# Reordered opening, separate PSUM banks for the gate rows, a Silu built from Sigmoid, and one half chunk issued earlier in the heads stage of a two-layer backbone

### What is the reference?

```python
def ada_modulation(cond, w_mod, b_mod):
    return jnp.split(jax.nn.silu(cond) @ w_mod + b_mod, 6, axis=-1)

def modulate(h, shift, scale):
    return h * (1 + scale) + shift

def mlstm_mixer(p_lat, p_ctx, b_gate, norm_g, need_ctx):
    ql, kl, vl, ol, gl = mlstm_inputs(p_lat, b_gate)     # gl: the 16 gate channels
...
def conv_module(u, g, dw, db, ln_g, ln_b):
    a = u * jax.nn.sigmoid(g)
    y = lax.conv_general_dilated(a, dw[:, None, :], ...) + db
...
    yf = ((yf - mu) * lax.rsqrt(var + EPS)).reshape(bsz, n, C_W) * ln_g + ln_b
    return jax.nn.silu(yf).astype(u.dtype)

for layer in range(DEPTH):
    sh1, sc1, g1, sh2, sc2, g2 = ada_modulation(c, w_mod[layer], b_mod[layer])
    px = modulate(rmsnorm(x, norm1_g[layer]), sh1, sc1) @ w_in[layer]
    pc = modulate(rmsnorm(xc, norm1_g[layer]), csh1, csc1) @ w_in[layer]
```

### What does the change do?

Four things are done. In the opening VectorE copies the modulation rows before the first weight split instead of after it, and the next two splits (`low_to(2)`, `low_to(3)`) come just before the low parts of tiles 0 and 4 instead of after them. In layer 0 the gate rows `gi` and `gf` get PSUM banks 3 and 5 and wait only for the gates, no longer for the copies that clear banks 1 and 0. In layer 0 the convolution's Silu, one ScalarE activation with scale and bias, becomes a scale and shift on VectorE, a Sigmoid on ScalarE and a product on VectorE, as layer 1 had it already. In the heads of both layers the first of the two half chunks of step 0 is issued before the second running maximum instead of after it.

```diff
--- before.py
+++ after.py
@@ -553,7 +553,7 @@
         def proj_bank(layer, n):
 
             if layer == 0:
-                return bank[2] if n == 2 else bank[n % 2]
+                return bank[{2: 2, 3: 3, 4: 5}[n]] if 2 <= n <= 4 else bank[n % 2]
             return bank[[2, 3, 4, 5, 0, 1, 6, 7][n] if n < 8 else n % 2]
 
         def head_bank(h):
@@ -715,6 +715,8 @@
                         mod_chunk(layer, EARLY[i[0]])
                     if layer and n < 6:
                         pe.wait_ge(root_ready, norm_no(1, 0) + n - 4)
+                    elif layer == 0 and n <= 6:
+                        pe.wait_ge(proj_ready[0], 2 if n == 5 else 1)
                     elif layer == 0 or n >= 10:
                         pe.wait_ge(proj_ready[layer], n - 1)
                     if kind in ("gi", "gf"):
@@ -803,12 +805,12 @@
                 mod_chunk(layer, CHUNK0 + 3)
 
                 for t in range(2 * MH):
-                    if t % 2:
+                    if t % 2 or t == 0:
                         mod_half_chunk(*head_unit(layer, t, 0))
                     if t < 2 * MH - 1:
                         pe.wait_ge(e_ready[layer], t + 1)
                         running_max(t + 1)
-                    if t % 2 == 0:
+                    if t % 2 == 0 and t:
                         mod_half_chunk(*head_unit(layer, t, 0))
                     mod_half_chunk(*head_unit(layer, t, 1))
                     pe.wait_ge(p_ready[layer], t + 1)
@@ -1279,18 +1281,11 @@
                     sc.wait_ge(cvar_mm, 2 * layer + ct + 1)
                     act_fn(csq[:, ct, lo:hi], bank[5 + ct][:, lo:hi], ACT.Sqrt, bias=eps).then_inc(croot_ready, 1)
 
-            def conv_sigmoid():
-                for ct in range(2):
-                    sc.wait_ge(cnorm_ready, 2 + ct + 1)
-                    act_fn(csq[:, ct, CTX:TOK], acc2[:, ct, CTX:TOK], ACT.Sigmoid).then_inc(csil_ready[1], 1)
-
-            def conv_silu(layer):
+            def conv_sigmoid(layer):
                 lo, hi = cols(layer, False)
                 for ct in range(2):
                     sc.wait_ge(cnorm_ready, 2 * layer + ct + 1)
-                    w = layer * 2 + ct
-                    act_fn(acc2[:, ct, lo:hi], acc2[:, ct, lo:hi], ACT.Silu, bias=vec[:, V_CB + w:V_CB + w + 1],
-                           scale=vec[:, V_CG + w:V_CG + w + 1]).then_inc(csil_ready[layer], 1)
+                    act_fn(csq[:, ct, lo:hi], acc2[:, ct, lo:hi], ACT.Sigmoid).then_inc(csil_ready[layer], 1)
 
             def mixer(layer):
                 lo, hi = cols(layer, False)
@@ -1334,7 +1329,7 @@
                     if layer == 0 and n == variance_at(layer):
                         conv_roots(layer)
                     if layer and (kind, i) == ("o", (0, LTB + 1)):
-                        conv_sigmoid()
+                        conv_sigmoid(layer)
                     if layer and kind == "g":
                         high_to(place["q", layer, 0] + 2)
                     if kind == "gf":
@@ -1359,11 +1354,11 @@
                         act_fn(fab[:, 2 * s:2 * s + 2, ct, :], fab_bank(layer, s, ct)[:, :].rearrange("p (b f) -> p b f", b=2),
                                ACT.Copy).then_inc(fab_ready[layer], 1)
                 if layer == 0:
-                    conv_silu(layer)
+                    conv_sigmoid(layer)
                 if layer == 0:
                     high_to(place["wout", layer, 0] + SPL)
                 for ct in range(2):
-                    sc.wait_ge(csil_ready[layer], 4 if layer else ct + 1)
+                    sc.wait_ge(csil_ready[layer], 4)
                     act_fn(y2[0][:, 2 + ct, lo:hi], acc2[:, ct, lo:hi], ACT.Copy).then_inc(csil_ready[layer], 1)
                 for ct in range(2):
                     sc.wait_ge(fy_mm[layer], ct + 1)
@@ -1649,8 +1644,8 @@
                 dve.wait_ge(root_ready, norm_no(layer, i))
                 link(V.reciprocal(rstd[:, lo:hi], rstd[:, lo:hi]))
                 if layer == 0 and i == 0:
+                    mod_rows(0)
                     low_to(1)
-                    mod_rows(0)
                     mod_cols(0)
                     amplitude(0, 0)
                 dve.wait_ge(amp_ready[layer][i], 1)
@@ -1670,9 +1665,11 @@
                         if k >= 2:
                             dve.wait_ge(hh_ready[layer][i], k - 1)
                     elif k >= 2:
+                        if layer == 0 and i == 0 and k == 2:
+                            low_to(AFTER_TILE[0])
                         low(k - 2)
-                        if layer == 0 and i == 0 and k - 2 in AFTER_TILE:
-                            low_to(AFTER_TILE[k - 2])
+                        if layer == 0 and i == 0 and k == 6:
+                            low_to(AFTER_TILE[4])
                         dve.wait_ge(h_ready[layer][i], k - 1)
                     for s in ss:
                         c = slice(s * 256, (s + 1) * 256)
@@ -1767,17 +1764,16 @@
                     dve.wait_ge(croot_ready, 2 * layer + ct + 1)
                     link(V.reciprocal(csq[:, ct, lo:hi], csq[:, ct, lo:hi]))
                     normed = V.tensor_tensor(acc2[:, ct, lo:hi], acc2[:, ct, lo:hi], csq[:, ct, lo:hi], ALU.mult)
-                    if layer:
-                        link(normed)
-                        w = layer * 2 + ct
-                        normed = V.tensor_scalar(acc2[:, ct, lo:hi], acc2[:, ct, lo:hi], vec[:, V_CG + w:V_CG + w + 1],
-                                                 vec[:, V_CB + w:V_CB + w + 1], ALU.mult, ALU.add)
-                    normed.then_inc(cnorm_ready, 1)
-                if layer:
-                    dve.wait_ge(csil_ready[layer], 2)
-                    for ct in range(2):
-                        V.tensor_tensor(acc2[:, ct, lo:hi], acc2[:, ct, lo:hi], csq[:, ct, lo:hi],
-                                        ALU.mult).then_inc(csil_ready[layer], 1)
+                    link(normed)
+                    w = layer * 2 + ct
+                    V.tensor_scalar(acc2[:, ct, lo:hi], acc2[:, ct, lo:hi], vec[:, V_CG + w:V_CG + w + 1],
+                                    vec[:, V_CB + w:V_CB + w + 1], ALU.mult, ALU.add).then_inc(cnorm_ready, 1)
+                if layer == 0:
+                    low_to(place["o", layer, 1] + SPL)
+                dve.wait_ge(csil_ready[layer], 2)
+                for ct in range(2):
+                    V.tensor_tensor(acc2[:, ct, lo:hi], acc2[:, ct, lo:hi], csq[:, ct, lo:hi],
+                                    ALU.mult).then_inc(csil_ready[layer], 1)
                 low_to(place["o", layer, 1] + SPL)
 
             def mixer_low(layer):
@@ -1786,7 +1782,7 @@
                 if layer == 0:
                     low_to(place["wout", layer, 0] + SPL)
                 for ct in range(2):
-                    dve.wait_ge(csil_ready[layer], 2 * layer + 2 + ct + 1)
+                    dve.wait_ge(csil_ready[layer], 4 + ct + 1)
                     V.tensor_tensor(y2[1][:, 2 + ct, lo:hi], acc2[:, ct, lo:hi], f(y2[0][:, 2 + ct, lo:hi]),
                                     ALU.subtract).then_inc(ycat_ready[layer], 1)
                 for ct in range(2):
```

### Where does the old version spend its time?

One profiled execution on the slowest core, in us unless ns is written; L12 is line 12 of the kernel. 1 busy time (PEld: TensorE's weight loads), 2 busy tenths in 40 slices (PEclk: granted clock), 3 DMA queues, 4 the chain that ended last, 5 costly groups with the idle time before them and its releaser, 6 DMA issues.

```text
span 1709.4 us, 22931 instructions
## 1 busy us (share of the span) xinstructions
PE 1660.6 (97%) x8811; PEld 1360.3 (80%) x8811; DVE 1153.9 (68%) x1266; ACT 904.9 (53%) x893; POOL 6.9 (0%) x11
## 2 busy tenths in 40 slices
PE   5899999999999999999989999999999999999998
PEld 2688757988888999988578888888888888888886
DVE  3785455632222323794558889898989889898987
ACT  3423532422212322554346777777777777677775
POOL 0000000000000000000000000000000000000000
PEclk9899999999999999999999999999999999999999
DMA  9535393233333232243847989898998989899893
GB/s 351 159 99 196 116 346 109 83 114 98 99 99 99 75 99 87 75 148 99 320 166 246 351 311 387 314 385 323 378 395 306 388 311 383 325 379 397 304 389 156
DMA packets 214554, 404.42 MB, mean 237 GB/s; under 512 B 8240, under 2 KB 80216, under 8 KB 214488
## 3 DMA queue, kind: packets, MB, share of 16 engines
q1 hardware_dynamic: 212464, 398.61, 65.4%
q0 software_dynamic: 1008, 3.67, 0.5%
q10 hardware_dynamic: 1016, 1.20, 0.2%
HBM read 401.36 MB, written 2.10 MB: 236 GB/s over the span
## 4 chain that ended last, share of the span: by engine, by line
PE 93%; DVE 3%; ACT 2%; DMA 1%; issue 1%; SPq 0%; DVEq 0%; ACTq 0%
PE bank L1072 19%; PE bank L624 12%; PE bank L625 12%; PE bank L626 12%; PE bank L1121 10%; PE bank L1076 10%; PE bank L1127 5%; PE bank L649 2%; PE bank L794 2%; PE bank L1042 1%; PE bank L777 1%; DMA raw<-in_w_in_dram 1%; PE bank L1023 1%; ACT wH L1193 1%; PE bank L783 1%
## 5 line engine op out<-in xcount | busy, mean ns | idle before, releaser
L2147 DVE TENSOR_TENSOR wL<-raw,wH 128x2048 fp32r<-128x2048 f32 x262 | 594.3, 2287 | 78.2 <-ACT wH L1541 78.0
L1541 ACT ACTIVATE wH<-raw 128x2048 fp32r<-128x2048 f32 x262 | 500.4, 1918 | 147.0 <-PE bank L1076 77.7
L1072 PE MATMUL bank<-wH,hTeH 128*128 128x512 f32 x704 | 281.6, 400 | 0.0
L1072 PE MATMUL bank<-wH,hTeL 128*128 128x512 f32 x704 | 279.1, 396 | 0.0
L1618 DVE TENSOR_TENSOR wL<-raw,wH 128x2048 fp32r<-128x2048 f32 (+1 forms) x67 | 151.1, 2257 | 168.7 <-ACT wH L1193 168.4
L624 PE MATMUL bank<-hH,wH 128*128 128x512 f32 (+1 forms) x624 | 233.5, 374 | 6.9 <-DVE wL L1618 6.6
L625 PE MATMUL bank<-hL,wH 128*128 128x512 f32 (+1 forms) x624 | 233.5, 374 | 0.0
L626 PE MATMUL bank<-hH,wL 128*128 128x512 f32 (+1 forms) x624 | 231.8, 372 | 0.0
L1193 ACT ACTIVATE wH<-raw 128x2048 fp32r<-128x2048 f32 (+1 forms) x67 | 125.9, 1882 | 145.5 <-PE bank L626 132.8
L1076 PE MATMUL bank<-wL,hTeH 128*128 128x512 f32 x704 | 193.3, 396 | 0.0
L1076 PEld LDWEIGHTS bank<-wL,hTeH 128*128 128x128 f32 x704 | 132.7, 188 | 32.3
(11 more groups left out here) (274 smaller groups left out, 2164.5 us busy)
## 6 DMA issues: line engine op xcount, KB each, us to landing
raw<-in_moe_w_gate_up_dram SPq DMA_DIRECT2D x160, 1024.0 KB
raw<-in_moe_w_down_dram SPq DMA_DIRECT2D x88, 1024.0 KB
raw<-in_w_mod_dram SPq DMA_DIRECT2D x48, 1024.0 KB
raw<-in_w_in_dram SPq DMA_DIRECT2D x22, 1024.0 KB
raw<-in_ffn_w_gate_up_dram SPq DMA_DIRECT2D x44, 512.0 KB
raw<-in_moe_w_gate_up_dram SPq DMA_DIRECT2D x32, 512.0 KB
raw<-in_ffn_w_down_dram SPq DMA_DIRECT2D x11, 1024.0 KB
raw<-in_w_out_dram SPq DMA_DIRECT2D x8, 1024.0 KB
```

The source lines that it names most:

```text
L1072: mm(o, hTe[m][:, k, :], w[:, i, :], start=k == 0 and m == 0, stop=False)
L1541: act_fn(wH[:, half, :], raw[:, n % RAW, :], ACT.Copy).then_inc(high_ready, 1)
L2147: V.tensor_tensor(wL[:, half, :], raw[:, n % RAW, :], f(wH[:, half, :]), ALU.subtract).then_inc(unit_ready, 1)
```

### What were the times without the change?

| | before |
|---|---|
| median of three runs | 1709.86 us |
| profiled execution, its own time | 1711.72 us |
| its span | 1709.4 us |
| PE busy | 1660.6 us (97%) |
| DVE busy | 1153.9 us (68%) |
| ACT busy | 904.9 us (53%) |
| share of the chain that ended last | PE 93%, DVE 3%, ACT 2%, DMA 1%, issue 1% |

### Faster or slower?

Run time stayed within half a per cent, down by 0.38%.

The changed kernel takes 1703.82 us (median of five, 1702.49 to 1704.57) against 1709.86 us before (median of five, 1707.38 to 1712.73). The medians differ by 6.0 us; the ratio is 0.9962 with a 95% interval of 0.9948 to 0.9976, so by the ratio it is faster by 6.5 us, between 4.1 and 8.9. The span of its profiled execution is 1701.9 us against 1709.4, 7.5 us less.

What follows compares the result with a forecast made beforehand. TensorE, busy 97% of the span, was taken to bound the kernel. Gains of 2.5 + 1.6 + 1.5 + 1.0 + 0.9 = 7.5 us gave 1702.4 us, 8 times in 10 within 1699.0 to 1706.8.

Steps and rivals of the forecast that it cites:

- Opening: Start of the kernel: modulation rows copied ahead of the first split bring the first projection matmul about 2.5 us earlier.
- Gate rows, the wait: Ahead of layer 0's gate rows: the 1.64 us wait for the f copy goes, counted as 1.6 us.
- Gate rows, the clock: Layer 0's gate rows and matmuls behind: a shorter clock fall, near layer 1's, saves 2.0 us, 1.5 counted.
- Heads, layer 0: Layer 0's heads: a half chunk of 1.07 us goes into a 1.4 us wait, gaining about 1.0 us.
- Heads, layer 1: Layer 1's heads: a half chunk of 1.07 us goes into a 2.4 us wait, gaining 0.9 us.
- Sigmoid form: Layer 0's convolution: ScalarE loses a table load, VectorE gains about 4 us, TensorE is held by Fourier rows' copies: 0.
- The other side: Heads: VectorE's second product or later split delays transfers, TensorE waits, clock falls in new places: 1713 us; slower given 0.03.

### Why was the prediction right in its total, with two terms off?

**Main cause.** The changed kernel is 6.0 us faster by the medians (1703.82 against 1709.86) because TensorE gets its first projection matmul 2.4 us earlier and because the 1.64 us of idle time ahead of layer 0's gate rows is gone, together with the low clock that it brought. Between the gate rows and the convolution's norm the changed kernel wins 5.05 us more: 1.64 is the wait, 3.13 are matmuls at 2.4 instead of 1.2 GHz (the four gate matmuls and the twelve behind them), and the last 0.3 is mostly a shorter wait for the copy of v. With the gate rows' banks and waits alone the kernel was 3.8 us faster (2.2 to 5.5). With the wait left in place and the idle time filled by useless matmuls it was 3.2 us faster (1.7 to 5.0), which shows that the clock makes up much of that part.

**The total is near in part by luck.** The forecast gain was 7.5 us. In the two profiled executions the spans differ by 7.5 us too, but the clock behind the gate rows gave 1.6 us more than counted (3.1 for 1.5) and the heads of layer 1 gave 1.6 us less (-0.7 for 0.9), and the two cancel.

**Opening: forecast 2.5 us, right.** Copying the modulation rows ahead of the first split lets TensorE transpose them while VectorE waits for the split's input. The first projection matmul moved from 45.73 to 43.30, 2.43 us, and the modulation columns, made from the transposed rows, started at 37.35 where 37.3 was forecast. The opening alone gave 3.9 us (2.1 to 6.0). Moving the next splits ahead of the low parts held nothing up: the columns came 2.47 us earlier and the first matmul 2.43, with no idle time of TensorE behind it. What that move does alone was not measured.

**Gate rows, the wait: forecast 1.6 us, right.** The rows' own banks removed 1.64 us.

**Gate rows, the clock: forecast 1.5 us, too small.** The traces show 3.1. The forecast took layer 1 as the model, where the clock falls behind the same four matmuls without a gap, and counted on a shorter fall in layer 0. In layer 0 it didn't fall at all: 1.00 in every stretch from 62 to 70 after the change, against 0.50 from 68 to 74 before. The same idle time of 1.65 us was also met by an execution in which the clock stayed up and the four matmuls took 1.88 us, so the cost of that gap varies from one execution to the next, and the mean gain need not be that of this pair of traces. Filling the gap won 3.2 us (1.7 to 5.0) without starting the gate rows sooner; the 3.8 us of the gate rows' banks and waits alone leave 2.2 us (0.6 to 3.9) when the wait of 1.64 is taken off.

In the opening, before as after, the first matmuls behind a long idle stretch start 0.43 us apart, later ones 0.23. The Trainium skill, "TensorE: Matmul & The Clock Gate", section "Wait — 56ns, not 53.3ns?", gives 426.7 ns for 512 columns at the lower clock; the trace agrees with that figure.

**Heads, layer 0: forecast 1.0 us, right.** The kernel was 0.86 us further ahead behind the second running maximum (7.85 to 8.71). The half chunk of the modulation product, issued ahead of that maximum, fits into TensorE's wait for the decays, which shrank from 1.47 to 0.61 us.

**Heads, layer 1: forecast 0.9 us, not found.** The wait shrank from 2.4 to 1.4 us, but the changed kernel's lead fell from 8.53 to 7.83 us, because TensorE's clock was at 1.2 GHz for longer over the matmuls behind it (0.50 and 0.70 granted in two stretches of 4 us, where it had been 0.60 and 0.98). The step that failed in this pair of traces is that a shorter wait is worth its length whatever the clock does behind it. With layer 1's old order put back, the changed kernel took 1702.06 us instead of 1703.82, with overlapping intervals: no gain of layer 1 can be seen, and none is excluded. The longer stretch is not tied to the new order: it came with the old order too, in the execution with the filled idle time (0.52 and 0.63 granted from 809 to 817), and in an execution with the new heads' order alone it was short. Whether the new order makes it more frequent stays open. The heads' order alone gave 1.9 us (0.2 to 3.6).

**Sigmoid form: forecast 0, right.** Alone it gave a ratio of 0.9997 (0.9987 to 1.0006). ScalarE loses a table load and VectorE gains 2.4 us of work (1.10 for the scale and shift, 1.29 for the product), less than the 4 us of the forecast. But TensorE's wait of 1.46 us ahead of the scores ends 0.1 us behind the last Fourier row's low part and stays as it was. The load that fell away took 1.28 us in the timeline before:

```profile
197.98 1.28 ACT L1292 ACT_TABLE_LOAD   x1
```

The Trainium skill, "ScalarE: Activation LUTs", section "What ACT_TABLE_LOAD costs", states about 1283 ns for the load itself, and the trace agrees. Off the critical path it bought nothing.

**The other side.** The forecast's strongest danger, a chunk late in the heads through VectorE's added work, did not come: the only wait of the changed kernel for a modulation chunk's weights is the one of 1.4 us in the opening. The clock fell in no new place either, only for longer in the heads of layer 1.

**What stays open.** The four parts measured one by one add up to 3.9 + 3.8 + 1.9 + 0.5 = 10.1 us, against 6.5 (4.1 to 8.9) together. Each part's interval is 1.5 us or more to either side, so the excess may be noise. It may also be the clock: its low stretches differed from execution to execution of similar kernels, and two parts can claim the same one. With the opening alone, for one, the low stretch behind the gate rows was shorter than before (3.4 us for 6.8), and a new one of 3.4 us lay in the heads of layer 0. This was not separated further.

### What carries over to other kernels?

Ahead of a short wait of TensorE, read the granted clock behind it as well: here 1.6 us of idle time cost 3.1 us more in slow matmuls in the kernel's profiled execution, and filling it with useless matmuls won 3.2 us. So give a short step banks of its own where its old bank's reader is what it waits for, and let a copy that starts another engine's work go ahead of a long split that nobody needs yet. Time several executions before a gain of one or two microseconds is believed, as the clock's low stretches move about.

### What did the runs show of the hardware?

An idle time of 1.65 us ahead of four small matmuls was followed by a fall to 0.50 in the kernel before (68 to 74), by a shorter one with the opening alone, and by none with the Sigmoid form alone, where nothing near that wait had been changed. From the stretches of the opening's run, then those of the Sigmoid's run:

```profile
66.00:68.00 2.00, 2.00 (x5) 0.87 (x4) 1.16 (x2) 1.36 (x3) 0.00 (x0) 0.68 0.00 0
68.00:70.00 2.00, 2.00 (x6) 1.52 (x6) 0.51 (x1) 1.97 (x3) 0.00 (x0) 0.50 0.90 223
70.00:72.00 2.00, 2.00 (x10) 1.65 (x9) 0.28 (x1) 1.99 (x3) 0.00 (x0) 0.97 0.79 304
```

```profile
66.00:68.00 2.00, 2.00 (x5) 0.45 (x6) 1.82 (x1) 1.09 (x3) 0.00 (x0) 1.00 0.00 0
68.00:70.00 2.00, 2.00 (x10) 1.59 (x10) 0.68 (x1) 1.97 (x3) 0.00 (x0) 1.00 0.48 72
70.00:72.00 2.00, 2.00 (x10) 1.64 (x9) 0.00 (x0) 1.97 (x3) 0.00 (x0) 1.00 1.05 401
```

The low stretches of the eight profiled executions, in us at 0.50 as worked out from the granted clock. Columns are the gate rows and the heads of layers 0 and 1, and layer 1's expert selection (890 to 904 us):

| kernel | gate rows 0 | heads 0 | gate rows 1 | heads 1 | experts |
|---|---|---|---|---|---|
| before | 6.8 | 0 | 3.4 | 3.4 | 6.8 |
| changed | 0 | 0 | 3.4 | 6.8 | 6.8 |
| opening alone | 3.4 | 3.4 | 0 | 3.4 | 3.4 |
| gate rows alone | 0 | 0 | 0 | 3.4 | 3.4 |
| idle time filled | 0 | 0 | 0 | 6.8 | 6.8 |
| heads' order alone | 6.8 | 0 | 0 | 3.4 | 3.4 |
| changed, layer 1's heads put back | 0 | 0 | 3.4 | 3.4 | 3.4 |
| Sigmoid form alone | 0 | 3.4 | 0 | 3.4 | 3.4 |

The four kernels without idle time ahead of layer 0's gate rows kept the clock up there; of the four with it, three did not. Elsewhere the stretches changed in kernels whose code in that place is the same, so a difference of one pair of traces at such a place is not yet an effect of the edit.
